# Channel sums of 28 layer norms by three bf16 matmuls on exact pieces, and an output projection through four PSUM banks, in an eight-core decoder trunk

### What is the reference?

```python
def layer_norm(x, g, b):
    mu = jnp.mean(x, axis=-1, keepdims=True)
    xc = x - mu
    var = jnp.mean(xc * xc, axis=-1, keepdims=True)
    return xc * lax.rsqrt(var + LN_EPS) * g + b

for i in range(DEPTH):                       # DEPTH = 4
    if i % 2 == 0:
        h = x @ w_in + b_in; val, gate = split(h)
        h = depthwise_causal_conv31(val * sigmoid(gate)) + b_dw
        mix = silu(layer_norm(h)) @ w_out + b_out
    else:
        mix = multiscale_pool(x)             # trailing means 2,4,8,16, per-group linear map, scale
    x = layer_norm(alpha * x + mix, ln1_g[i], ln1_b[i])
    x = layer_norm(alpha * x + swiglu(x), ln2_g[i], ln2_b[i])
```

### What was edited?

`ln_finish` gets a switch `split`. With it each float32 sum tile t is taken apart into three bf16 pieces: hi = bf16(t), mid = bf16(t - hi), lo = bf16(t - hi - mid), by two ACT copies and two DVE subtractions. hi and mid lie in a buffer of the two-deep ring `lnX`, lo in t itself. Three bf16 matmuls with a bf16 matrix of 1/1024 (`onesb`) are accumulated in the PSUM bank that the float32 matmul wrote. The switch is on for 28 of the 31 norms of 512 columns: all but the ln1 of groups 0 and 1 in layer 0 and the ln2 of group 2 in layer 3. The norms inside the convolution and the two half-width norms at the very end stay as they were. Apart from that the output projection of the first group goes through the banks 0 to 3 in turn instead of 2 and 3.

```diff
+        onesb = sb("onesb", [128, 128], BF16)
...
         def consts():
+            S.op("dve", lambda e: e.memset(onesb[:], 1.0 / D), writes=[("OB",)], dur=0.2, boost=BOOST)
...
+        def pieces(t, tk):
+
+            i = flip("lnX")
+            p = lnX[:, i, :].bitcast(BF16)
+            hi, mid, lo = p[:, 0:NT], p[:, NT:NP], t.bitcast(BF16)[:, 0:NT]
+            S.op("act", lambda e: e.activation(out=hi, in_=t, func=AF.Copy), reads=tk, writes=[("LX", i)], dur=0.65)
+            S.op("dve", lambda e: e.tensor_tensor(out=t, in0=t, in1=hi, op=ALU.subtract),
+                 reads=tk + [("LX", i)], writes=tk, dur=DV)
+            S.op("act", lambda e: e.activation(out=mid, in_=t, func=AF.Copy), reads=tk, writes=[("LX", i)], dur=0.65)
+            S.op("dve", lambda e: e.tensor_tensor(out=lo, in0=t, in1=mid, op=ALU.subtract),
+                 reads=tk + [("LX", i)], writes=tk, dur=DV)
+            return (hi, mid, lo), ("LX", i)
+
-        def ln_finish(st, tiles, banks, out):
+        def ln_finish(st, tiles, banks, out, split=False):
...
-            def mm(e):
-                e.matmul(ps[:, bm, 0:n], onesm, s_, start=True, stop=True)
-                return e.matmul(ps[:, bq, 0:n], onesm, q_, start=True, stop=True)
-            S.op("pe", mm, reads=sk + qk + [("C0",)], writes=[("PS", bm), ("PS", bq)], dur=1.75 * n / NT)
+            if split:
+                for t, tk, bk in ((s_, sk, bm), (q_, qk, bq)):
+                    three, pk = pieces(t, tk)
+
+                    def mm(e, three=three, bk=bk):
+                        ins = None
+                        for j in range(3):
+                            ins = e.matmul(ps[:, bk, :], onesb[:], three[j], start=(j == 0), stop=(j == 2))
+                        return ins
+                    S.op("pe", mm, reads=tk + [pk, ("OB",)], writes=[("PS", bk)], dur=3 * PE_MM)
+            else:
+                (the two float32 matmuls as before)
...
 (in ln2)
-            ln_finish(st, tiles, banks, ln2_out(q, L, part))
+            ln_finish(st, tiles, banks, ln2_out(q, L, part), L < DEPTH - 1 or q < 2)
...
-        FREE = {"in": (0, 1), "cv": 2, "o": (2, 3), "ln": (2, 3), "st": 2, "st1": 2}
+        FREE = {"in": (0, 1), "cv": 2, "o": (0, 1, 2, 3), "ln": (2, 3), "st": 2, "st1": 2}
...
 (in conv_out)
-                b = bk["o"][c % 2]
+                b = bk["o"][c % len(bk["o"])]
...
-            ln_finish(bk["st1"], tiles, bk["ln"], ln1_out(q, L))
+            ln_finish(bk["st1"], tiles, bk["ln"], ln1_out(q, L), L > 0 or q > 1)
...
 (in pool_out)
-            ln_finish(st, tiles, banks, ln1_out(q, L))
+            ln_finish(st, tiles, banks, ln1_out(q, L), True)
```

More of the change, by code:

```diff
@@ L481, in ln_finish, with mm @@
             n = width(st)
-            def mm(e):
-                e.matmul(ps[:, bm, 0:n], onesm, s_, start=True, stop=True)
-                return e.matmul(ps[:, bq, 0:n], onesm, q_, start=True, stop=True)
-            S.op("pe", mm, reads=sk + qk + [("C0",)], writes=[("PS", bm), ("PS", bq)], dur=1.75 * n / NT)
+            if split:
[8 more added lines that the diff above has]
+            else:
+                def mm(e):
+                    e.matmul(ps[:, bm, 0:n], onesm, s_, start=True, stop=True)
+                    return e.matmul(ps[:, bq, 0:n], onesm, q_, start=True, stop=True)
+                S.op("pe", mm, reads=sk + qk + [("C0",)], writes=[("PS", bm), ("PS", bq)], dur=1.75 * n / NT)
             i = flip("lnX")
```

### Where does the old version spend its time?

How to read it: one execution, slowest core, us unless ns; L and a number is a source line. 1 busy time by engine, 2 the same in 40 slices (tenths; PEclk the granted TensorE clock), 3 DMA queues, 4 the chain that set the end, 5 groups by cost and what they waited for, 6 DMA issues and landing times.

```text
span 2412.7 us, 31189 instructions; the slowest of 8 cores (2394.5 to 2412.7 us)
## 1 busy us (share of the span) xinstructions
PE 2317.9 (96%) x12178; PEld 1076.0 (45%) x12412; DVE 1538.6 (64%) x2431; ACT 1146.6 (48%) x1792; POOL 218.4 (9%) x412
## 2 busy tenths in 40 slices
PE   5968999999999999999999999999999999999997
PEld 2433444444444444444444444444444444444444
DVE  4455758679837982746667735866993599355255
ACT  4556536445434553365354654644544264424034
POOL 1000110000100010000101000000000001010110
PEclk9988999999999999999999999999999999999998
DMA  9996876544545454567754476654444445466564
GB/s 214 206 189 121 167 139 137 99 83 71 84 70 83 71 83 70 83 122 162 133 109 83 81 169 127 139 107 78 69 80 71 77 69 92 69 107 141 92 97 111
DMA packets 112738, 262.60 MB, mean 109 GB/s; under 512 B 12112, under 2 KB 47184, under 8 KB 112592
## 3 DMA queue, kind: packets, MB, share of 16 engines
q0 software_dynamic: 58752, 192.18, 47.9%
q1 hardware_dynamic: 53840, 68.42, 10.1%
HBM read 422.29 MB, written 17.83 MB: 182 GB/s over the span
## 4 chain that ended last, share of the span: by engine, by line
PE 92%; DMA 2%; ACT 2%; DVE 2%; issue 1%; SPq 0%; POOL 0%; DVEq 0%; ACTq 0%
PE ps L970 92%; DMA sb_R<-x 1%; DMA ud<-sb_ust 1%; ACT sb_Y L756 1%; ACT sb_hT L756 0%; DVE sb_R L506 0%; ACT sb_xT L873 0%; DVE sb_R L518 0%; DVE sb_R L516 0%; ACT sb_xT L532 0%; ACT sb_sgF L616 0%; DVE sb_lnQ L434 0%; DVE sb_lnS L432 0%; DVE sb_hT L618 0%; ACT sb_vbt L681 0%
## 5 line engine op out<-in xcount | busy, mean ns | idle before, releaser
L970 PE MATMUL ps<-sb_xT,sb_wF 128*128 128x512 bf16 x5508 | 1229.5, 380 | 18.4 <-ACT sb_xT L532 10.7
L970 PEld LDWEIGHTS ps<-sb_xT,sb_wF 128*128 128x128 bf16 x5632 | 549.0, 98 | 682.9 <-issue 18.9
L970 PE MATMUL ps<-sb_hT,sb_wF 128*128 128x512 bf16 x2581 | 575.4, 379 | 3.6 <-issue 0.5
L618 DVE TENSOR_TENSOR sb_hT<-ps,sb_sgF 128x512 bf16<-128x512 f32 x352 | 242.6, 689 | 411.8 <-PE ps L970 390.7
L616 ACT ACTIVATE sb_sgF<-ps 128x512 f32<-128x512 f32 x352 | 209.7, 596 | 504.8 <-PE ps L970 502.1
L970 PEld LDWEIGHTS ps<-sb_hT,sb_wF 128*128 128x128 bf16 x2640 | 257.5, 98 | 314.1 <-issue 4.8
L425 ACT ACTIVATE sb_lnX<-sb_R 128x512 f32<-128x512 f32 (+1 forms) x231 | 140.6, 614 | 356.0 <-DVE sb_R L597 202.1
L597 DVE TENSOR_TENSOR sb_R<-sb_R,ps 128x512 f32<-128x512 f32 (+1 forms) x264 | 176.6, 669 | 182.6 <-PE ps L970 178.0
L970 PE MATMUL ps<-sb_xT,sb_wM 128*128 128x512 bf16 x992 | 232.2, 389 | 40.7 <-ACT sb_xT L873 24.2
L543 ACT ACTIVATE sb_R<-sb_R,sb_cst 128x512 f32<-128x512 f32 (+1 forms) x262 | 199.4, 793 | 10.1 <-DVE sb_R L518 5.5
L354 POOL DMA_DIRECT2D sb_wF<-wgu x198 | 104.7, 529 | 1080.7 <-PE ps L970 1080.7
(11 more groups left out here) (104 smaller groups left out, 1326.9 us busy)
## 6 DMA issues: line engine op xcount, KB each, us to landing
sb_wF<-wgu POOLq DMA_DIRECT2D x198, 512.0 KB, 5.5
sb_wF<-wd POOLq DMA_DIRECT2D x120, 352.0 KB, 4.5
sb_x<-ud SPq DMA_DIRECT2D x128, 287.5 KB, 6.7
sb_wM<-win POOLq DMA_DIRECT2D x32, 512.0 KB, 7.6
sb_wM<-wout POOLq DMA_DIRECT2D x32, 512.0 KB, 6.5
ud<-sb_ust SPq DMA_DIRECT2D x64, 144.0 KB, 6.5
sb_Y<-sb_Y SPq DMA_DIRECT2D x112, 64.0 KB, 3.6
y<-sb_R SPq DMA_DIRECT2D x12, 512.0 KB, 6.5
```

The source lines that it names most:

```text
L618: S.op("dve", lambda e: e.tensor_tensor(out=hT[:, jj, h * NT:(h + 1) * NT], in0=ps[:, bu, :], in1=sgF[:, i, :], op=ALU.mult), reads=[("PS" ...
L970: r = self.e.matmul(*a, **k)
```

### What were the times without the change?

| | |
|---|---|
| time, median of 3 (lowest to highest) | 2414.7 us (2412.09 to 2418.18) |
| profiled execution: time, span of the slowest core | 2414.25 us, 2412.7 us |
| spans of the 8 cores | 2394.5 to 2412.7 us |
| PE (matmul) busy | 2317.9 us (96%) |
| DVE busy | 1538.6 us (64%) |
| ACT busy | 1146.6 us (48%) |
| POOL busy | 218.4 us (9%) |
| PE's share of the chain that ended last | 92% |

### What happened to the run time?

About level: a run takes 0.38% less time than it did.

The changed kernel takes 2408.74 us (median), the kernel before, run beside it, 2417.23 us. The ratio is 0.9962 with a 95% interval of 0.9949 to 0.9974: 9.2 us faster on 2414.7 us, with 6.3 to 12.3 us in the interval. The forecast was 19 us faster.

A forecast was written before the change was run, and what follows sets the result against it. The prediction took TensorE to bound the kernel where the change acts most: 2414.7 - 20 (sums) - 2 (banks) + 3 (new waits) = about 2396 us, range 2386 to 2410 us.

The forecast's parts named there:

- the price of the float32 sums: Norm sums on TensorE: float32 matmuls cost 2.04 us a norm; replacing them saves 0.72 us a norm, 20 us over 28.
- six bf16 matmuls at 0.22 us: Replacement sums of a norm on TensorE: 0.22 us per bf16 matmul of 512 columns, 1.32 us for six.
- TensorE sets the time in the middle: Stretches 400 to 700 and 1900 to 2200 us: TensorE is full, so work it sheds there comes off the end.
- The added work of VectorE and ScalarE is covered: 28 norms: some 75 us more VectorE and 69 us ScalarE; VectorE stays below TensorE, the other pair's FFN covers later norms.
- 3 us for new small waits: Allowance added to the forecast time for new small waits, 3 us, no place in the kernel named.
- the way to the other side: Stage changes: pieces hold both lnX buffers, 28 norms lose over 1 us each, about 2425 us; slower by over 0.3%: 0.07.
- 2 us from the four banks: First group: the four banks touch one 4.7 us wait on the sum's additions, gaining 2 us at most.

### Why was the prediction wrong: right mechanism, a term of the sum too large?

The kernel got 9.2 us faster, not 19. The step that failed is the price of the float32 sums, the largest term of the forecast. It was read as 2.04 us a norm from the busy time of their group, 61.2 us. (The forecast calls that 15 norms, but 61.2 / 15 is 4.08; the group holds 30 norms, since each float32 matmul shows as two records, and 2.04 is the quotient by 30.) TensorE was held for 1.72 us a norm, 0.86 us a matmul by the distance between starts. Doing each float32 sum of the 28 norms twice in the kernel before made the kernel 46 us slower (42 to 50), which is 0.82 us each for 56 matmuls (0.75 to 0.89) and not 1.02. The forecast then subtracted six bf16 matmuls at 0.22 us, a price taken from a group of 5632 in long runs, where overlap hardly counts. One side of the difference had the overlap in it and the other had not. The saving is 1.72 - 1.29 = 0.43 us a norm, 12.0 us in all, in place of 0.72 and 20. The float32 term was 0.32 us a norm too large; the bf16 term, 1.32 against 1.29, was nearly right.

The Trainium skill, "FP8 and Floating Point Precision", section "TensorE Precision Notes", says that a true float32 matmul makes four passes through the array. The trace agrees in the sum: 0.86 us is four times the 0.215 us between two bf16 matmuls here, although it shows a float32 matmul as two records, 0.43 us apart and 592 ns long. The Trainium skill, "TensorE: Matmul & The Clock Gate", section "Step-by-step: what each phase is for", tells latency from the gap back to back, because the drain of one matmul lies over the fill of the next; the trace agrees, with 379 ns in flight and 0.215 us from start to start.

Point by point, where "the middle" is the distance from a core's first to its last FFN matmul that reads `xT`, as the mean over the cores of one profile (2171.1 us before, 2161.3 after):

- "TensorE sets the time in the middle": right. It was busy all 1800 us from 400 to 2200 us before and 1798 after, at a granted clock of 1.00. What was saved there came off the end, less new waits: with the float32 sums put back in the place of the bf16 ones and all else as changed, the middle grew by 12.4 us and the kernel by 0.56% or 13.5 us (ratios to the kernel before of 1.0018 and 0.9962).
- "The added work of VectorE and ScalarE is covered": right. VectorE rose from 73% to 79% of the stretch from 400 to 700 us (77% was forecast), and over the whole kernel the added work was 63 us of VectorE and 59 us of ScalarE (75 and 69 were forecast). With both subtractions and the second copy cut to 2 columns the time stayed the same (ratio to the kernel before 0.9964, against 0.9962 with them).
- "3 us for new small waits": about right, but it was an allowance for which the prediction named no place. Two waits of 1.9 us together are new in the middle on every core. They are there too with the subtractions cut to 2 columns, so they come from the order that the static schedule now has: one norm falls just before the step from up to down projections, and its table loads and nine of its vector operations stand ahead of the gated product that TensorE needs.
- "The pieces hold both buffers of the scratch ring `lnX`, and TensorE waits at changes of stage", the way to the other side: it did not happen; in the middle no other wait for ScalarE or VectorE over 0.2 us appeared on any core.
- "2 us from the four banks": wrong. The banks alone made the kernel 3.1 us slower (1.0 to 5.6; why stays open), and next to the bf16 sums they changed nothing that can be measured (ratio to the kernel before 0.9967 without them, 0.9962 with them). The wait of 4.7 us that they were to relieve was seen on one core of the profile; the start differs from core to core, and others of them waited up to 5.4 us for the weights `wout` there instead. With the banks alone one core still waited 3.7 us for the same additions.

With the right price and without the 2 us for the banks the forecast's own sum gives 2414.7 - 12 + 3 = 2406 us, and 0.9962 of 2414.7 is 2405.5 us. That the two agree so closely is partly luck, since the gain is known only to within 6.3 to 12.3 us. The measured time lies inside the stated range of 2386 to 2410 us, but the gain is half of what was forecast.

### What carries over to other kernels?

Price a short group of pipelined matmuls by the time from its first start to the next group's start, not by its busy time or its mean; above all, do not subtract a price with overlap from one without. Where TensorE is full and another engine has a quarter of its time free, TensorE time exchanged for vector work comes off the kernel nearly in full: here 12.0 us less of TensorE, for 63 us of VectorE and 59 us of ScalarE, made the middle 9.8 us and the kernel 9.2 us shorter. In a statically ordered kernel allow a few microseconds for the new order itself (1.9 us of waits here), and look for them at the steps between stages.

### What did the runs show of the hardware that was not expected?

A float32 matmul of 128x128 by 512 columns shows in the trace as two records of 592 ns each, starting 0.43 us apart, and holds TensorE for 0.86 us, at a granted clock of 1.00. Three bf16 matmuls of the same width hold it for 0.65 us. The busy time of the float32 ones, 1.02 us each, overstates the 0.86 us by the overlap with the next matmul, and doubling 56 of them cost 46 us, 0.82 us each (0.75 to 0.89).
